# GpSimd takes half of the second tile's first-key one-hots, VectorE adds eight gathered slots in their place

## The chip, the cores and the metric

The kernel runs on one core of one Trainium2 chip. The metric is the device time of one execution in microseconds (us). Before the change the median of three runs is 3158.11 us (3154.92 to 3158.42).

## What is computed

The reference is a two-layer encoder trunk over 256 tokens of width 2048, all in fp32. Layer 0 mixes tokens by attention and an mLSTM, layer 1 by a pooling mixer, and each layer ends with an expert retrieval (PEER). Only the end of that retrieval is touched:

```python
expert = jnp.take_along_axis(cand_idx, pos, axis=-1)     # 8 heads x 16 experts per token
gate = jax.nn.softmax(best, axis=-1)
...
act = gelu(einsum('tkd,td->tk', u[e], xt))
return einsum('tk,tkd->td', g * act, v[e])               # 128 rows of v per token
```

An expert's number is 128 times its first key plus its second key (128 keys each).

## The kernel before

The 256 tokens are two tiles of 128. The value rows `v` are used in two halves. The first 1024 columns are **dense**: for each token a 128 x 128 table W of weights by first and second key is made, and all of `v` is read in 128 pieces of 512 KB, each multiplied by the table (line 1607, ring of 4 buffers, loads issued by SP). The last 1024 columns are **gathered**: GpSimd issues one indirect DMA of 512 KB for each of the 2 x 128 pairs (tile, expert place), into a ring of 8 slots (line 458), and VectorE adds slot times weight to the residual `h` (`add_v`, line 1137).

Tables W come from one-hots. Each group ("quad") of 4 tokens needs two sets: the one-hot of the first key, and that of the second key times the weight. TensorE multiplies them (`spread`, line 1590) and ScalarE copies the product into W (line 731). A tile has 32 quads. For tile 0 ScalarE makes the one-hots, while the tile-1 dots run. For tile 1 VectorE does, once the dots are done: one operation of 128 x 512 for the first keys of a quad (line 1156) and four of 128 x 128 for the second keys (line 1160), into two buffers, so quad q waits until quad q-2 has been spread (semaphore `spread_mm`). This stretch is called **the window** below.

In the window TensorE also adds the first 16 gathered slots, those of tile 0, places 0 to 15, as products with a diagonal matrix (`diagonal`, line 1598), one behind every second quad. TensorE's order is: spread of an even quad, spread of the odd quad, diagonal. The list `gathered` sets the order of the gathers: the 16 of the diagonals, then tile 1 and tile 0 in turn, at the end 16 of tile 1 alone. A gather waits until the slot that it overwrites has been used: slot users are the diagonals (`diag_mm`) and then `add_v` (`vacc_done`).

Behind the window TensorE does the 128 dense pieces, VectorE the 240 `add_v`, each waiting for the last one on the same tile, and then `add_dense` (line 1169). All this happens once in each layer.

```python
for q in range(QUADS):
    one_hots(L, q)
add_diagonals(L)
for j in range(NV):
    add_v(L, j)
add_dense(L)
```

Of the kernel before, what the change touches and what calls it, by code (L numbers as in the profile page):

```python
# [16 lines left out]
ALU = mybir.AluOpType  # L17
# [3 lines left out]
P = 128  # L21
D = 2048
TB = 2
# [32 lines left out]
VD, VG = 1024, D - 1024  # L56
VH = VD // 2
VR, DR = 8, 4
HK = PH * PK
ND, DG = 16, 2  # L60
GROUPS = TB * PH
ROWS = GROUPS * PK
EVENTS = PH + 2
# [8 lines left out]
def hybrid_encoder(nc, x, consts, poolm, w_proj, w_gates, w_out, b_gate, conv_w, q_gain, k_gain,  # L72
                   ml_gain, gains, layer_scale, pool_w, wq, keys, pu0, pvg0, pvd0, pu1, pvg1, pvd1, out):
    pu, pvg, pvd = [pu0, pu1], [pvg0, pvg1], [pvd0, pvd1]
    with ExitStack() as ctx:
# [79 lines left out]
        def spare(*shape):  # L155
# [82 lines left out]
            s_mm a_ready at_mm at_ready c_mm c_ready i_mm i_ready n_mm comb_done  # L238
            y_sq y_ms y_root mo_sig hm_ready ymt_mm ymt_ready part_done part_added out_mm h_ready
            q_mm q_ready sc_done sc_free bd_ready ex_done idx_ready  # L240
            xp_ready ux_tp ux_ev ux_mm picked dot_done gelu_done w_ready st_mm st_ready hot_act hot_dve spread_mm spread_ev diag_ready diag_mm
            vd_used vacc_done dense_done acc_evac
            pool_mm pool_act pool_dve py_mm h1_ready fin_ready
            dve act""".split()
# [14 lines left out]
        v_got = [ctx.enter_context(nc.semaphore(f"v_got{i}")) for i in range(VR)]  # L259
        vd_got = [ctx.enter_context(nc.semaphore(f"vd_got{i}")) for i in range(DR)]  # L260

        gathered = [(0, hk) for hk in range(ND)]
        for i in range(HK - ND):
            gathered += [(1, i), (0, ND + i)]
        gathered += [(1, hk) for hk in range(HK - ND, HK)]
        NV = len(gathered) - ND

        def landed(m, ring):

            return 16 * (m // ring + 1)  # L270
# [135 lines left out]
        def _(pool):  # L406
# [39 lines left out]
            def gather_v(L, m):  # L446

                t, hk = gathered[m]
                if m >= VR + ND:
                    pool.wait_ge(s["vacc_done"], L * NV + m - VR - ND + 1)  # L450
                elif m >= VR:
                    pool.wait_ge(s["diag_mm"], L * ND + m - VR + 1)
                elif m >= 4:
                    pool.wait_ge(s["dot_done"], (L + 1) * NDOT)
                else:
                    pool.wait_ge(s["q_mm"], (L + 1) * EVENTS)
                    pool.wait_ge(s["ux_mm"], (L + 1) * NUX)
                nc.gpsimd.indirect_dma_start(  # L458
                    vslots[m % VR], None, pvg[L],
                    bass.IndirectOffsetOnAxis(idx_all[:, t * PH + hk // PK, hk % PK:hk % PK + 1], 0)  # L460
                ).then_inc(v_got[m % VR], 16)

            for L in range(LAYERS):
                for n in range(ROWS):
                    gather_u(L, n)
                for m in range(ROWS):
                    gather_v(L, m)


# [314 lines left out]
        def _(v):  # L784
# [343 lines left out]

            def add_v(L, j):

                m = j + ND
                t, hk = gathered[m]
                v.wait_ge(v_got[m % VR], L * 16 * ROWS // VR + landed(m, VR))
                if j >= 2:
                    v.wait_ge(s["vacc_done"], L * NV + (j if gathered[m - 1][0] == t else j - 1))
                acc = h[:, t, VD:D]
                vec.scalar_tensor_tensor(acc, vslots[m % VR], wv[:, t, hk:hk + 1], acc, ALU.mult, ALU.add  # L1137
                                         ).then_inc(s["vacc_done"], 1)
# [9 lines left out]
            def one_hots(L, q):  # L1148

                b = q % 2  # L1150
                if q == 0:
                    v.wait_ge(s["st_ready"], TB * L + 2)
                if q >= 2:
                    v.wait_ge(s["spread_mm"], QUADS * (TB * L + 1) + q - 1)
                ts = slice(QT * q, QT * q + QT)
                vec.tensor_tensor(goh1[:, b], iota.unsqueeze(1).to_broadcast([P, QT, P]),
                                  sT[:, 0, ts].unsqueeze(2).to_broadcast([P, QT, P]), ALU.is_equal)
                for i in range(QT):
                    t = QT * q + i
                    ins = vec.tensor_scalar(goh2[:, b, i], iota, sT[:, 1, t:t + 1], sT[:, 2, t:t + 1], ALU.is_equal, ALU.mult)  # L1160
                ins.then_inc(s["hot_dve"], 1)
# [23 lines left out]
            for L in range(LAYERS):  # L1185
# [61 lines left out]
                weigh(L, 1)  # L1247
                for q in range(QUADS):
                    one_hots(L, q)
                add_diagonals(L)  # L1250
                for j in range(NV):
                    add_v(L, j)
                add_dense(L)
            for t in range(TB):
# [5 lines left out]
        def _(pe):  # L1260
# [321 lines left out]
            def spread(L, t, q):  # L1582

                n = QUADS * t + q
                o1, o2 = (oh1, oh2) if t == 0 else (goh1, goh2)
                pe.wait_ge(s["hot_dve" if t else "hot_act"], QUADS * L + q + 1)
                if n >= 2:
                    pe.wait_ge(s["spread_ev"], TB * QUADS * L + n - 1)
                for i in range(QT):
                    ins = mm(psum[4 + q % 2][:, i * P:(i + 1) * P], o1[:, q % 2, i], o2[:, q % 2, i], start=True, stop=True)  # L1590
                ins.then_inc(s["spread_mm"], 1)

            def diagonal(L, i):

                pe.wait_ge(v_got[i % VR], L * 16 * ROWS // VR + landed(i, VR))
                pe.wait_ge(s["diag_ready"], L * ND + i + 1)
                for c in range(2):
                    ins = mm(psum[6 + c][:, 0:VG // 2], diag[:, i % DG], vslots[i % VR][:, c * VG // 2:(c + 1) * VG // 2],  # L1598
                             start=i == 0, stop=i == ND - 1)
                ins.then_inc(s["diag_mm"], 1)  # L1600

# [150 lines left out]
```

## Time and profile before

| | |
|---|---|
| median of the runs | 3158.11 us |
| profiled execution: its own time, its span | 3154.75 us, 3153.0 us |
| busy: TensorE, VectorE, GpSimd, ScalarE | 2291.8, 2180.9, 1018.4, 677.8 us |
| mean granted TensorE clock | 0.852 of full speed |
| HBM read | 1055 MB, 335 GB/s over the span |
| chain that ended last: DMA, TensorE, VectorE | 46%, 32%, 11% of the span |

The busy times are shares of different stages, so none of them tells the bound. The stretch to read is the end of each layer: the window (about 1268 to 1330 us in layer 0 and 2607 to 2669 us in layer 1) and the dense stage with its tail (to 1800 and 3139 us).

### The profile page before, as it was taken

How to read it: one execution, taken by the hardware profiler on the slowest of the kernel's cores; microseconds unless marked ns; L12 is line 12 of the kernel's file. 1: busy time of each engine (PE TensorE's matmuls, PEld its weight loads, DVE VectorE, ACT ScalarE, POOL GpSimd, SP SyncE). 2: the span in 40 equal slices, each digit the busy share in tenths (PEclk: the TensorE clock that was granted, in tenths of full speed). 3: DMA queues.
4: the chain of work that ended last, by engine and by line, in shares of the span. 5: the costliest groups of instructions: out<-in, count | busy, mean ns of one | idle time of the engine just before them, and what ended most of it. 6: DMA issues, size and time to landing. Idle time of an engine off the chain costs nothing.

```text
span 3153.0 us, 25964 instructions
## 1 busy us (share of the span) xinstructions
PE 2291.8 (73%) x9248; PEld 1702.9 (54%) x9248; DVE 2180.9 (69%) x3263; ACT 677.8 (21%) x1645; POOL 1018.4 (32%) x1028
## 2 busy tenths in 40 slices
PE   8999998487863410999999575878634109999994
PEld 4685544477762310666666345877523106666662
DVE  1341113888888999866666749888889998666667
ACT  1241110122228930300000001222289303000000
POOL 0000001323334333354444413233343333445444
PEclk9999999799985555999999787999855559999997
DMA  5433244899899999699999948998999996999998
GB/s 207 152 114 134 107 177 154 330 368 398 343 377 414 421 422 422 206 409 409 409 409 409 378 189 324 373 397 347 366 418 422 422 421 207 410 409 409 409 409 335
DMA packets 194528, 1059.08 MB, mean 336 GB/s; under 512 B 21856, under 2 KB 22240, under 8 KB 121312
## 3 DMA queue, kind: packets, MB, share of 16 engines
q0 software_dynamic: 147456, 805.37, 63.5%
q1 hardware_dynamic: 46944, 252.06, 20.2%
q8 instruction: 74, 1.21, 0.2%
q14 instruction: 54, 0.44, 0.0%
HBM read 1055.24 MB, written 2.10 MB: 335 GB/s over the span
## 4 chain that ended last, share of the span: by engine, by line
DMA 46%; PE 32%; DVE 11%; issue 4%; another core or an unknown queue 3%; POOL 2%; ACT 1%; DVEq 0%; SPq 0%; ACTq 0%; POOLq 0%
DMA xnT<-pvg,idx_all 22%; DMA arena<-pu,idx_all 21%; PE bank L1284 6%; PE bank L1524 6%; DVE arena L1111 4%; DVE h L1137 4%; PE bank L1558 3%; PE bank L1369 3%; PE bank L1565 3%; DMA arena<-pvg,idx_all 2%; PE bank L1590 2%; PE bank L1598 2%; PE low L1489 1%; PE low L1478 1%
## 5 line engine op out<-in xcount | busy, mean ns | idle before, releaser
L1111 DVE CUSTOM_DVE_ANT_0 arena<-arena,low 128x2048 f32<-128x2048 f32 x420 | 953.9, 2286 | 143.9 <-DMA arena<-pu,idx_all 142.3
L1607 PE MATMUL low<-arena 128*128 128x512 f32 x2048 | 879.6, 592 | 0.1
L443 POOL DMA_INDIRECT arena<-pu,idx_all x456 | 458.0, 1004 | 1241.6 <-DVE idx_all L1085 742.4
L1607 PEld LDWEIGHTS low<-arena 128*128 128x128 f32 x2048 | 604.7, 295 | 274.9 <-DMA arena<-pvd 1.0
L1137 DVE SCALAR_TENSOR_TENSOR h<-arena,cst,h 128x1024 f32<-128x1024 f32 x240 | 308.1, 1286 | 162.0 <-DMA arena<-pvg,idx_all 160.3
L1137 DVE SCALAR_TENSOR_TENSOR h<-xnT,cst,h 128x1024 f32<-128x1024 f32 x240 | 307.7, 1285 | 161.3 <-DMA xnT<-pvg,idx_all 158.0
L458 POOL DMA_INDIRECT arena<-pvg,idx_all x256 | 252.9, 988 | 289.6 <-DVE h L1137 207.6
L458 POOL DMA_INDIRECT xnT<-pvg,idx_all x256 | 251.7, 983 | 289.7 <-DVE h L1137 220.1
L1590 PE MATMUL bank<-arena 128*128 128x128 f32 x512 | 132.8, 441 | 201.5 <-ACT arena L719 201.5
L1558 PE MATMUL bank<-xnT,arena 128*128 128x128 f32 x1792 | 249.1, 291 | 0.0
L1524 PE MATMUL bank<-xnT,arena 128*128 128x256 f32 (+1 forms) x1280 | 232.4, 344 | 22.2 <-DMA arena<-wq 18.6
L1565 PE MATMUL bank<-cst,arena 128*128 128x128 f32 x896 | 152.1, 296 | 121.2 <-DVE cst L1120 47.0
L491 ACT ACTIVATE arena<-h 128x2048 f32<-128x2048 f32 x10 | 19.1, 1905 | 1014.5 <-DVE h L1169 946.0
L1558 PEld LDWEIGHTS bank<-xnT,arena 128*128 128x128 f32 x1792 | 235.2, 205 | 0.0
L1590 PEld LDWEIGHTS bank<-arena 128*128 128x128 f32 x512 | 114.0, 328 | 220.6 <-ACT arena L719 220.6
L1524 PEld LDWEIGHTS bank<-xnT,arena 128*128 128x128 f32 x1280 | 208.0, 196 | 44.6 <-DMA arena<-wq 19.8
L1579 PE MATMUL bank<-cst,arena 128*128 128x128 f32 x8 | 2.8, 448 | 310.5 <-DVE cst L1126 310.5
L683 ACT ACTIVATE arena<-bank 128x512 f32<-128x512 f32 x224 | 133.7, 597 | 327.0 <-PE bank L1565 320.5
L1284 PE MATMUL bank<-arena,xnT 128*128 128x512 f32 x448 | 199.9, 602 | 2.0 <-issue 1.6
L1565 PEld LDWEIGHTS bank<-cst,arena 128*128 128x128 f32 x896 | 108.0, 152 | 140.2 <-DVE cst L1120 50.2
L1579 PEld LDWEIGHTS bank<-cst,arena 128*128 128x128 f32 x8 | 1.2, 203 | 311.5 <-DVE cst L1126 311.5
L710 ACT ACTIVATE arena<-cst,arena 128x128 f32<-128x128 f32 x512 | 155.8, 389 | 0.1
(215 smaller groups left out, 2149.6 us busy)
## 6 DMA issues: line engine op xcount, KB each, us to landing
arena<-pvd SPq DMA_DIRECT2D x256, 512.0 KB
arena<-w_proj SPq DMA_DIRECT2D x22, 2048.0 KB, 7.7
arena<-wq SPq DMA_DIRECT2D x16, 2048.0 KB
arena<-w_out SPq DMA_DIRECT2D x9, 2048.0 KB, 7.7
arena<-pu,idx_all POOLq DMA_INDIRECT x512
gB<-gains SPq DMA_DIRECT2D x5, 1024.0 KB
xnT<-pvg,idx_all POOLq DMA_INDIRECT x256
arena<-pvg,idx_all POOLq DMA_INDIRECT x256
```

Of the source, the lines that this page charges most:

```text
L443: nc.gpsimd.indirect_dma_start(U[t][slot], None, pu[L], bass.IndirectOffsetOnAxis(row(n), 0)).then_inc(u_got[t][slot], 16)
L458: nc.gpsimd.indirect_dma_start(vslots[m % VR], None, pvg[L], bass.IndirectOffsetOnAxis(idx_all[:, t * PH + hk // PK, hk % PK:hk % PK + 1], ...
L683: activation(UXT[i % 2][:, 4 * b:4 * b + 4], psum[4][:, :].rearrange("p (a b) -> p a b", a=4), ACT.Copy).then_inc(s["ux_ev"], 1)
L710: ins = activation(oh[:, b, i], iota, ACT.Square, scale=-1.0, bias=sT[:, x, t:t + 1])
L1111: vec.tensor_tensor_reduce(out=u, in0=u, in1=low[:, :] if staged else xns[t], scale=1.0, scalar=0.0, op0=ALU.mult, op1=ALU.add, accum_out= ...
L1137: vec.scalar_tensor_tensor(acc, vslots[m % VR], wv[:, t, hk:hk + 1], acc, ALU.mult, ALU.add).then_inc(s["vacc_done"], 1)
L1284: ins = mm(psum[4 + t][:, :], xnT[:, HALF * hf + k, t * P:(t + 1) * P], wslot[slot][:, k], start=hf == 0 and k == 0, stop=hf == 1 and k == ...
L1524: ins = mm(psum[6][:, p_ * S + t0 * P:p_ * S + t1 * P], wq_slots[slot][:, k, p_ * P:(p_ + 1) * P], xnT[:, k, t0 * P:t1 * P], start=k == 0, ...
L1558: ins = mm(psum[5][:, i % 4 * P:(i % 4 + 1) * P], UXT[i % 2][:, c], xnT[:, c, 0:P], start=c == 0, stop=c == KC - 1)
L1565: ins = tr(psum[4][:, x * P:(x + 1) * P], UX[i % UP][:, (4 * b + x) * P:(4 * b + x + 1) * P], ident)
L1590: ins = mm(psum[4 + q % 2][:, i * P:(i + 1) * P], o1[:, q % 2, i], o2[:, q % 2, i], start=True, stop=True)
L1607: ins = mm(psum[2 * t + c][:, 0:VH], W[t][:, :, n], vdense[:, n % DR, c * VH:(c + 1) * VH], start=n == 0, stop=n == NK - 1)
```

## The change

GpSimd makes the first-key one-hots of the even quads of tile 1, as four operations of 128 x 128 (`tensor_scalar`, compare with a scalar per partition) in place of VectorE's one of 128 x 512. TensorE waits for both engines before an even quad. VectorE keeps the rest, and behind quads 3, 7, 11, ..., 31 adds one gathered slot of tile 1 (places 0 to 7). To that end the eight slots are moved forward in `gathered`, one behind every two slots for diagonals, and GpSimd issues the gathers of the window between its one-hots. The rest of the list begins with tile 0 and tile 1 in turn and ends with 8 of tile 1 alone.

```diff
-        gathered = [(0, hk) for hk in range(ND)]
+        gathered, taken = [], []
+        for i in range(ND):
+            gathered.append((0, i))
+            taken.append(2 * i + 1)
+            if i % 2:
+                n = len(gathered) - 1 - i
+                gathered.append((1, n))
+                taken.append(2 * i + 1)
...
         for i in range(HK - ND):
-            gathered += [(1, i), (0, ND + i)]
-        gathered += [(1, hk) for hk in range(HK - ND, HK)]
+            gathered += [(0, ND + i), (1, NW + i)]
+        gathered += [(1, hk) for hk in range(HK - ND + NW, HK)]
...
+            def first_one_hots(L, q):
+
+                if q == 0:
+                    pool.wait_ge(s["st_ready"], TB * L + 2)
+                if q >= 2:
+                    pool.wait_ge(s["spread_mm"], QUADS * (TB * L + 1) + q - 1)
+                for i in range(QT):
+                    t = QT * q + i
+                    ins = nc.gpsimd.tensor_scalar(goh1[:, q % 2, i], iota, sT[:, 0, t:t + 1], None, ALU.is_equal)
+                ins.then_inc(s["hot_pool"], 1)
...
-                for m in range(ROWS):
+                for m in range(VR):
+                    gather_v(L, m)
+                m = VR
+                for q in range(QUADS):
+                    if by_pool(q):
+                        first_one_hots(L, q)
+                    while m - VR < len(taken) and taken[m - VR] <= q - 2:
+                        gather_v(L, m)
+                        m += 1
+                for m in range(m, ROWS):
                     gather_v(L, m)
...
-                vec.tensor_tensor(goh1[:, b], iota.unsqueeze(1).to_broadcast([P, QT, P]),
-                                  sT[:, 0, ts].unsqueeze(2).to_broadcast([P, QT, P]), ALU.is_equal)
+                if not by_pool(q):
+                    vec.tensor_tensor(goh1[:, b], iota.unsqueeze(1).to_broadcast([P, QT, P]),
+                                      sT[:, 0, ts].unsqueeze(2).to_broadcast([P, QT, P]), ALU.is_equal)
...
                     one_hots(L, q)
+                    for j in range(NW):
+                        if taken[acc_at[j]] == q:
+                            add_v(L, j)
                 add_diagonals(L)
-                for j in range(NV):
+                for j in range(NW, NV):
                     add_v(L, j)
...
                 pe.wait_ge(s["hot_dve" if t else "hot_act"], QUADS * L + q + 1)
+                if t and by_pool(q):
+                    done = [i for i in range(QUADS) if by_pool(i)]
+                    pe.wait_ge(s["hot_pool"], len(done) * L + done.index(q) + 1)
```

`by_pool(q)` is true for even q, `NW` is 8, and `diag_at` and `acc_at` are the places of the diagonals' and the other slots in `gathered`.

**GpSimd, start of the window in layer 0.** A row stands for one instruction, or several alike; xnT and arena hold the 8 slots, gB the one-hots. Before, the eight first gathers are followed by those that wait for diagonals:

```order
L458 DMA xnT<-pvg,idx_all 128x1024 [waits ux_mm,q_mm] x4
L458 DMA arena<-pvg,idx_all 128x1024 [waits dot_done] x4
L458 DMA xnT<-pvg,idx_all 128x1024 [waits diag_mm] x4
L458 DMA arena<-pvg,idx_all 128x1024 [waits diag_mm] x4
L458 DMA xnT<-pvg,idx_all 128x1024 [waits diag_mm] x4
```

Now:

```order
L471 DMA arena<-pvg,idx_all 128x1024 [waits dot_done] x4
L484 ISA
L484 TENSOR_SCALAR gB<-cst,arena 128x128 [waits st_ready]
L484 TENSOR_SCALAR gB<-cst,arena 128x128 x3
L484 TENSOR_SCALAR gB<-cst,arena 128x128 [waits spread_mm]
L484 TENSOR_SCALAR gB<-cst,arena 128x128 x3
L471 DMA xnT<-pvg,idx_all 128x1024 [waits diag_mm]
L484 TENSOR_SCALAR gB<-cst,arena 128x128 [waits spread_mm]
L484 TENSOR_SCALAR gB<-cst,arena 128x128 x3
L471 DMA xnT<-pvg,idx_all 128x1024 [waits diag_mm]
L471 DMA xnT<-pvg,idx_all 128x1024 [waits vacc_done]
L484 TENSOR_SCALAR gB<-cst,arena 128x128 [waits spread_mm]
```

The one-hots of quad 0 stand behind four gathers. From quad 4 on there are one and two gathers in turn between the one-hots of one even quad and the next, and all of it is in one queue. The row ISA, which stands there once in the program, is a reload of GpSimd's library of operations that the build puts ahead of its first `tensor_scalar`.

**VectorE, the first quads of the window.** Before, five operations for each quad:

```order
L1156 TENSOR_TENSOR gB<-cst,arena 128x512
L1160 TENSOR_SCALAR gB<-cst,arena 128x128 x4
L1156 TENSOR_TENSOR gB<-cst,arena 128x512
L1160 TENSOR_SCALAR gB<-cst,arena 128x128 x4
L1156 TENSOR_TENSOR gB<-cst,arena 128x512
```

Now the first four quads, and the first add:

```order
L1195 TENSOR_SCALAR gB<-cst,arena 128x128 x4
L1191 TENSOR_TENSOR gB<-cst,arena 128x512
L1195 TENSOR_SCALAR gB<-cst,arena 128x128 x8
L1191 TENSOR_TENSOR gB<-cst,arena 128x512
L1195 TENSOR_SCALAR gB<-cst,arena 128x128 x4
L1171 SCALAR_TENSOR_TENSOR h<-xnT,cst,h 128x1024
```

Two operations of 128 x 512 in four quads are gone, and one add of 128 x 1024 has come.

## Rows read from the trace of the kernel before

**Rows 1.** The page's head.

```profile
span 3153.0 us, 25964 instructions
```

**Rows 2.** Busy time by stretch: from:to, length; PE, PEld, DVE, ACT, POOL busy; clock, DMA, GB/s.

```profile
1280.00:1300.00 20.00, 20.00 (x114) 14.50 (x114) 18.46 (x56) 8.49 (x17) 5.48 (x6) 1.00 0.48 136
...
1345.00:1769.00 424.00, 424.00 (x990) 291.78 (x988) 265.06 (x207) 0.00 (x0) 200.60 (x206) 1.00 1.03 409
1770.00:1800.00 30.00, 0.00 (x0) 0.00 (x0) 28.43 (x23) 0.00 (x0) 16.81 (x17) 0.55 0.87 346
```

**Rows 3.** Timeline at the end of the layers: start us, length us, engine, line, operation.

```profile
1699.45 70.12 PE L1607 MATMUL low<-arena 128*128 128x512 f32 x163
...
1778.48 5.45 DVE L1137 SCALAR_TENSOR_TENSOR h<-xnT,cst,h 128x1024 f32<-128x1024 f32 x4
...
1795.14 5.45 DVE L1137 SCALAR_TENSOR_TENSOR h<-arena,cst,h 128x1024 f32<-128x1024 f32 x4
1800.51 2.48 DVE L1169 TENSOR_TENSOR h<-low,h 128x512 f32<-128x512 f32 x4
...
3133.93 5.45 DVE L1137 SCALAR_TENSOR_TENSOR h<-arena,cst,h 128x1024 f32<-128x1024 f32 x4
```

**Rows 4.** The chain that ended last, inside the window.

```profile
1283.25 1.78 PE bank L1590 x16
1285.04 1.72 PE bank L1598 x4
1286.76 2.00 PE bank L1590 x16
1288.76 1.72 PE bank L1598 x4
```

**Rows 5.** Timeline inside the window, VectorE and GpSimd; in brackets idle before and its releaser.

```profile
1284.18 0.69 DVE L1156 TENSOR_TENSOR gB<-cst,arena 128x512 f32<-128x512 f32 x1 [0.37 <-PE bank L1590]
1284.79 1.11 DVE L1160 TENSOR_SCALAR gB<-cst,arena 128x128 f32<-128x128 f32 x4
1285.82 0.68 DVE L1156 TENSOR_TENSOR gB<-cst,arena 128x512 f32<-128x512 f32 x1
...
1287.03 0.94 POOL L458 DMA_INDIRECT xnT<-pvg,idx_all  x1 [2.54 <-PE bank L1598]
```

**Rows 6.** Timeline at the start of the window in both layers, GpSimd and TensorE.

```profile
1268.74 0.94 POOL L458 DMA_INDIRECT arena<-pvg,idx_all  x1 [0.31 <-issue]
1269.95 3.78 PE L1590 MATMUL bank<-gB 128*128 128x128 f32 x16 [2.33 <-DVE gB L1160]
1269.98 1.32 POOL L458 DMA_INDIRECT arena<-pvg,idx_all  x1 [0.30 <-issue]
...
2608.76 3.78 PE L1590 MATMUL bank<-gB 128*128 128x128 f32 x16 [2.33 <-DVE gB L1160]
2608.80 1.32 POOL L458 DMA_INDIRECT arena<-pvg,idx_all  x1 [0.30 <-issue]
```

**Rows 7.** Groups of instructions: count, busy us, mean ns of one, idle before.

```profile
L1160 DVE TENSOR_SCALAR gB<-cst,arena 128x128 f32<-128x128 f32 x256 | 71.2, 342 | 0.0
L1137 DVE SCALAR_TENSOR_TENSOR h<-arena,cst,h 128x1024 f32<-128x1024 f32 x240 | 308.1, 1286 | 162.0 <-DMA arena<-pvg,idx_all 160.3
L1126 DVE TENSOR_TENSOR cst<-cst 128x128 f32<-128x128 f32 x4 | 1.2, 290 | 0.8 <-ACT cst L667 0.8
L1156 DVE TENSOR_TENSOR gB<-cst,arena 128x512 f32<-128x512 f32 x64 | 44.0, 688 | 13.1 <-PE bank L1590 8.1 <-ACT arena L697 3.0
L1742 POOL MEMSET const-float32-0.0<- 128x1 f32 x1 | 0.1, 99 | 0.2 <-issue 0.2
L458 POOL DMA_INDIRECT xnT<-pvg,idx_all x256 | 251.7, 983 | 289.7 <-DVE h L1137 220.1 <-PE bank L1598 46.8 <-issue 22.8
L710 ACT ACTIVATE arena<-cst,arena 128x128 f32<-128x128 f32 x512 | 155.8, 389 | 0.1
L543 ACT ACT_TABLE_LOAD x6 | 7.7, 1283 | 0.1
```

More of the change, by code:

```diff
@@ L59 @@
 HK = PH * PK
-ND, DG = 16, 2
+ND, DG, NW = 16, 2, 8
 GROUPS = TB * PH
@@ L240, in hybrid_encoder @@
             q_mm q_ready sc_done sc_free bd_ready ex_done idx_ready
-            xp_ready ux_tp ux_ev ux_mm picked dot_done gelu_done w_ready st_mm st_ready hot_act hot_dve spread_mm spread_ev diag_ready diag_mm
+            xp_ready ux_tp ux_ev ux_mm picked dot_done gelu_done w_ready st_mm st_ready hot_act hot_dve hot_pool spread_mm spread_ev diag_ready diag_mm
             vd_used vacc_done dense_done acc_evac
@@ L260, in hybrid_encoder, with by_pool @@
         vd_got = [ctx.enter_context(nc.semaphore(f"vd_got{i}")) for i in range(DR)]
-        gathered = [(0, hk) for hk in range(ND)]
-        for i in range(HK - ND):
-            gathered += [(1, i), (0, ND + i)]
-        gathered += [(1, hk) for hk in range(HK - ND, HK)]
-        NV = len(gathered) - ND
+        gathered, taken = [], []
[6 more added lines that the diff above has]
+                taken.append(2 * i + 1)
+        diag_at = [m for m, (t, hk) in enumerate(gathered) if t == 0]
+        for i in range(HK - ND):
+            gathered += [(0, ND + i), (1, NW + i)]
+        gathered += [(1, hk) for hk in range(HK - ND + NW, HK)]
+        acc_at = [m for m in range(len(gathered)) if m not in diag_at]
+        NV = len(acc_at)
+        def by_pool(q):
+            return q % 2 == 0
         def landed(m, ring):
@@ L448, in gather_v @@
                 t, hk = gathered[m]
-                if m >= VR + ND:
-                    pool.wait_ge(s["vacc_done"], L * NV + m - VR - ND + 1)
+                if m >= VR and m - VR in diag_at:
+                    pool.wait_ge(s["diag_mm"], L * ND + diag_at.index(m - VR) + 1)
                 elif m >= VR:
-                    pool.wait_ge(s["diag_mm"], L * ND + m - VR + 1)
+                    pool.wait_ge(s["vacc_done"], L * NV + acc_at.index(m - VR) + 1)
                 elif m >= 4:
@@ L1129, in add_v @@
             def add_v(L, j):
-                m = j + ND
+                m = acc_at[j]
                 t, hk = gathered[m]
                 v.wait_ge(v_got[m % VR], L * 16 * ROWS // VR + landed(m, VR))
-                if j >= 2:
-                    v.wait_ge(s["vacc_done"], L * NV + (j if gathered[m - 1][0] == t else j - 1))
+                same = [i for i in range(j) if gathered[acc_at[i]][0] == t]
+                if same:
+                    v.wait_ge(s["vacc_done"], L * NV + same[-1] + 1)
                 acc = h[:, t, VD:D]
@@ L1593, in diagonal @@
             def diagonal(L, i):
-                pe.wait_ge(v_got[i % VR], L * 16 * ROWS // VR + landed(i, VR))
+                m = diag_at[i]
+                pe.wait_ge(v_got[m % VR], L * 16 * ROWS // VR + landed(m, VR))
                 pe.wait_ge(s["diag_ready"], L * ND + i + 1)
                 for c in range(2):
-                    ins = mm(psum[6 + c][:, 0:VG // 2], diag[:, i % DG], vslots[i % VR][:, c * VG // 2:(c + 1) * VG // 2],
+                    ins = mm(psum[6 + c][:, 0:VG // 2], diag[:, i % DG], vslots[m % VR][:, c * VG // 2:(c + 1) * VG // 2],
                              start=i == 0, stop=i == ND - 1)
```

## The prediction

> **What bounds the kernel now.** The profiled execution took 3154.75 us for a span of 3153.0 [rows 1], 3.4 below the median of the runs (3158.11). Two layers end in the same way, so I read one and double it. I began with the busy times by stretch, because the shares over the whole span mix stages. In the window TensorE is busy all of the time and the DMA engines half of it, at 136 GB/s; in the dense stage TensorE is busy 424.00 of 424 us and DMA is full at 409 GB/s; from 1770 TensorE does nothing and DMA still moves data [rows 2]. So three limits follow one another. The timeline at the end shows the last: the dense products stop at 1699.45 + 70.12 = 1769.6, and `add_v` goes on until `add_dense` at 1800.5, a tail of 31 us that waits for gathered slots alone [rows 3]. Twelve adds of this tail, all on tile 1, take 1795.14 - 1778.48 = 16.66 us, or 1.39 each [rows 3].
>
> So a gather that is moved out of the tail into the half-empty DMA time of the window is worth 1.39 us, if the window doesn't get longer by it. Whatever lengthens the window moves the whole dense stage back, since TensorE has no gap there to catch up in.
>
> What bounds the window is read from the chain of waits: it lies on TensorE, spread of two quads 1.78 or 2.00, diagonal 1.72, nothing else [rows 4]. One pair of quads is 3.50 in its short form. The 2.00 holds 0.22 of waiting for VectorE. VectorE itself is close behind: it waits only 0.37 for TensorE in the piece shown [rows 5].
>
> **The change part by part.**
>
> *Eight slots leave the tail.* 8 x 1.39 = 11.1 us less per layer. The eight that go are of the tail's tile-1 run, where each add waits for the one before. The DMA time for eight gathers more in the window is there: at half load some 30 us of 62 are free, and eight gathers need 8 x 1.28 (0.524 MB at 409 GB/s) = 10.3.
>
> *VectorE.* It loses 16 operations of 128 x 512; started back to back they count 0.60 each (1284.79 - 1284.18 [rows 5], 0.688 alone [rows 7]), in all 9.8 us. It gains 8 adds of 1.286 [rows 7], 10.3 us. In four quads that is 1.2 off and 1.3 on. The total costs nothing, as TensorE covers it; without that cover it would cost 0.5. The even quads become 0.60 shorter, so I expect the 0.22 on TensorE to go: seven times in the window, 1.5 us less per layer.
>
> *GpSimd's operation.* The trace of before holds no such operation, so its time t has to be bounded. From below: one element costs GpSimd 0.099 in a memset [rows 7], and 128 elements at VectorE's pace, (0.688 - 0.290)/384 per element [rows 7], 0.13; together 0.24. From above the nearest row of GpSimd itself is a gather's issue, 0.98, though that is another kind of work; the nearest row of this work is ScalarE's one-hot operation, 0.389 [rows 7]. VectorE's own operation on the same shape, also a compare with a scalar per partition, takes 0.342 [rows 7]. I take 0.34, the row with the same operation and size, and keep 0.24 and 0.98 as ends. Four operations are then 1.37 us.
>
> *The start of the window.* GpSimd comes to quad 0 only behind its four gathers that wait for the dots. The last of them is issued from 1269.98 to 1271.30, while TensorE spreads quad 0 at 1269.95 already; layer 1 shows the same, 2610.12 against 2608.76 [rows 6]. So TensorE would start at 1271.30 + 1.37 = 1272.7, which is 2.7 us late in each layer. Everything behind it is moved by that. (Ends: 2.3 at t = 0.24, 5.3 at 0.98.)
>
> *Two gathers between two one-hots.* A gather occupies GpSimd for 1.24, from one start to the next (1269.98 - 1268.74 [rows 6]). The slots free up with the end of a diagonal (1286.76 [rows 4]) and the gather starts at 1287.03 [rows 5], 0.27 later. Where two stand in a row, the next one-hots are done 0.27 + 2 x 1.24 + 1.37 = 4.12 behind that diagonal, and TensorE wants them after its next pair, 3.50: 0.6 us late. In the order now this happens seven times in the window, so 4.3 us per layer. Where one gather stands, 0.27 + 1.24 + 1.37 = 2.9 is in time. The add that frees the second slot costs nothing more: VectorE does it while TensorE does the diagonal. (Ends: 4t - 0.75 per time, 0.2 at t = 0.24; at 0.98 the single gathers come late as well.)
>
> *The library reload ahead of the first one-hot.* It stands in GpSimd's queue behind the eighth gather, once. No row shows one; the nearest is ScalarE's load of a function table, 1.28 [rows 7]. I take 1.3, with 0 as the lower end. The Trainium skill (GPSIMD Engine Reference, section Instruction dispatch) states some 6 us for the first call into freshly loaded code, with no instruction for it in a profile. By that figure the sum below would be 4.7 higher, about 3153. No run here shows it yet.
>
> *Edits that cost nothing.* The waits that TensorE, VectorE and GpSimd gain are single semaphores whose work is counted above. SP's dense loads wait for nothing new. The tail's order (tile 0 first) keeps the tiles alternating.
>
> *Sum.* Per layer: -11.1 + 2.7 + 4.3 - 1.5 = -5.6. Two layers -11.2, with the reload -9.9. Against the profiled execution 3144.9, against the median **3148.2**. With t as the only unknown a layer comes to -16.5 + 32t, so every 0.1 us of t is worth 6.4 us of the kernel, and the gain is gone at t = 0.5.
>
> **The rivals.** About 6.3 us (0.2%) is what a measurement of this kernel can tell from no change.
>
> *GpSimd is quick.* At t = 0.24 two layers come to -17.7: 3140.4. For it speaks only that an operation of one element is short; against it that a scalar per partition has to be fetched too.
>
> *GpSimd eats the gain.* With t between 0.40 and 0.58 the lateness at the seven double gathers and the start give it all back: at t = 0.5, 3158 - 1 + 1.3 = 3158. ScalarE's 0.389 shows that an engine can be slower than VectorE at this, and its place is the queue of GpSimd in the window. A dear reload leads here as well.
>
> *VectorE and GpSimd hold each other up (slower).* If the two cannot be in the same memory path at once, their operations in the window take turns. In four quads VectorE then has 16 x 0.257 (1.03 for four, 1285.82 - 1284.79 [rows 5]) + 2 x 0.60 + 1.29 = 6.6, and GpSimd 8 x 0.34 = 2.7: 9.3, where four quads take 7.22 now (two of 3.50 and 3.72 [rows 4]). That is 2.1 us eight times, 17 per layer, and with the start, 2.7, against 11.1 a loss of 8.6: 3158.1 + 17.2 + 1.3 = 3177. It decides from 1.05 us of mutual waiting in four quads on. Against it: a gather issued in the middle of VectorE's operations takes 0.94 [rows 5], no more than the mean of all, 0.98 [rows 7]. But issuing a gather is not reading a tile.
> The Trainium skill speaks for this one (SBUF — State Buffer, section Who interferes with whom): VectorE and GpSimd share a port pair, held exclusively for a whole instruction by a VectorE instruction in a two-port mode, or with two SBUF inputs against a GpSimd instruction that reads SBUF. By that rule the adds and most one-hot operations here would count. The trace of before, with no GpSimd arithmetic in it, neither shows nor excludes it for these operations.
>
> *The change doesn't do what it says:* the early adds could wait for their slots. I see no room for it: each is gathered two pairs or more ahead, 7 us, and a gather of 1.28 at half load lands long before.
>
> **How the numbers follow.** The forecast, 3142 to 3152, has a chance of 0.36; quick GpSimd (below that) 0.08; gain eaten (3152 to 3164) 0.27; slower 0.29, of which something over half lies below 3174, as only a part of the turns need be taken. So faster by over 0.2% 0.44, within 0.2% 0.27, slower 0.29. The likeliest single case is 3148. For the range I take 3140 as the low end, GpSimd's lower bound, and 3174 as the high end, which leaves out full turns, t above 0.65 and all that is beyond, some 0.13; 0.03 lies below.
>
> **What would show it.** In the profile after: `tensor_scalar` on GpSimd at starts 0.3 to 0.4 apart; the first spread about 2.7 us later behind the dots than before, in layer 0 later by the reload; the chain in the window with GpSimd in it once in four quads, for about 0.6; the window some 5.5 us longer in each layer; DMA in the window at 50% more; a tail of about 20 us in place of 31, with four adds at 1.39 apart less in each of two groups. The prediction is wrong if GpSimd's operations are spaced 0.5 or more, if VectorE's 0.342 and 1.286 grow in the window (the turns), or if the tail does not shrink by eight adds.

## The result, and the profile after

The changed kernel takes 3199.22 us (median of four runs, 3194.68 to 3201.85) against 3157.42 for the kernel before (four runs, 3154.92 to 3158.42): a ratio of 1.0135, 95% interval 1.0119 to 1.015. It is 42 us slower, where 10 us faster was forecast, and above the range. The profiled execution took 3197.32 us for a span of 3195.5.

Below, "the window of a layer" is measured from the end of the dots to the first dense product: from ScalarE's 128 x 128 activation that closes the dots to the first matmul of L1649 (L1607 before). The timeline of the kernel before has both ends of it for layer 0:

```profile
1266.02 0.31 ACT L667 ACTIVATE cst<-cst 128x128 f32<-128x128 f32 x1 [135.59 <-DVE cst L1111]
...
1329.93 5.31 PE L1607 MATMUL low<-arena 128*128 128x512 f32 x12
```

That is 63.9 us (63.5 in layer 1). After, the timeline of the changed kernel shows the window's ends and the tail:

```profile
1263.94 0.31 ACT L700 ACTIVATE cst<-cst 128x128 f32<-128x128 f32 x1 [136.07 <-DVE cst L1144]
...
1359.12 3.17 PE L1649 MATMUL low<-arena 128*128 128x512 f32 x7
...
1779.71 19.05 PE L1649 MATMUL low<-arena 128*128 128x512 f32 x44
...
1808.90 5.45 DVE L1171 SCALAR_TENSOR_TENSOR h<-xnT,cst,h 128x1024 f32<-128x1024 f32 x4
1814.45 5.45 DVE L1171 SCALAR_TENSOR_TENSOR h<-arena,cst,h 128x1024 f32<-128x1024 f32 x4
1819.82 2.48 DVE L1204 TENSOR_TENSOR h<-low,h 128x512 f32<-128x512 f32 x4
```

The window is now 95.2 us (96.1 in layer 1): 31.3 and 32.6 longer. The tail runs from 1779.71 + 19.05 = 1798.8 to `add_dense` at 1819.8, so 21 us where it was 31 [rows 3]; of the adds of tile 1 alone, two groups of four are left at its end where before there were four. So per layer the tail gave back about 10 us of the 11.1 that were forecast (9.9 in layer 0, 10.5 in layer 1), the window took 32, and two layers of 21 to 22 make the 42 us.

Where the window's time went is read from TensorE's group in it (the groups of instructions from 1262 to 1365: count, busy us, mean ns, idle before them):

```profile
L1631 PE MATMUL bank<-gB 128*128 128x128 f32 x256 | 38.2, 312 | 26.5 <-issue 24.6 <-DVE gB L1195 1.9
```

TensorE waited 26.5 us for one-hots; before, its chain had no wait but the 0.22 at an even quad [rows 4]. The profile puts 24.6 of it down to "issue". TensorE waits for two semaphores there, and the later one is GpSimd's, as the next view shows. It is the timeline of the changed kernel, with the start of the window and then one round of four quads:

```profile
1267.90 0.97 POOL L471 DMA_INDIRECT arena<-pvg,idx_all  x1 [0.30 <-issue]
1268.99 2.37 POOL L484 TENSOR_SCALAR gB<-cst,arena 128x128 f32<-128x128 f32 x4
1271.45 3.75 PE L1631 MATMUL bank<-gB 128*128 128x128 f32 x16 [5.92 <-issue]
...
1311.30 1.03 POOL L471 DMA_INDIRECT xnT<-pvg,idx_all  x1 [0.16 <-issue]
1312.47 2.76 POOL L484 TENSOR_SCALAR gB<-cst,arena 128x128 f32<-128x128 f32 x4
1315.38 1.03 POOL L471 DMA_INDIRECT xnT<-pvg,idx_all  x1 [0.16 <-issue]
1316.71 0.94 POOL L471 DMA_INDIRECT xnT<-pvg,idx_all  x1 [0.30 <-issue]
1317.68 3.99 POOL L484 TENSOR_SCALAR gB<-cst,arena 128x128 f32<-128x128 f32 x4
1319.44 1.27 DVE L1171 SCALAR_TENSOR_TENSOR h<-arena,cst,h 128x1024 f32<-128x1024 f32 x1
1321.77 2.02 PE L1631 MATMUL bank<-gB 128*128 128x128 f32 x16 [2.70 <-issue]
1321.84 1.03 POOL L471 DMA_INDIRECT arena<-pvg,idx_all  x1 [0.17 <-issue]
```

Three things are to be seen. In this round GpSimd is never idle for anything but its own issue: gather, one-hots, two gathers, one-hots, from 1311.30 to 1321.84. So its queue has become the bound, and four quads take 10.54 us where they took 7.22 [rows 4]. (Other rounds of the window are longer; the last section has them.) TensorE starts at 1321.77, 0.1 behind the end of GpSimd's one-hots (1317.68 + 3.99 = 1321.67); the 2.70 of "issue" is this wait. And the four operations are not always the same length: 2.37 at the window's start, where VectorE is idle but for the first 0.15 us; 2.76 beside VectorE's one-hots; 3.99 where an add of VectorE (1319.44) lies in them.

One more wait ties GpSimd here. The even quads all use the same one of the two buffers, so their one-hots also wait for the spread of the even quad before. VectorE's second-key one-hots for the quad of 1312.47, which wait for the same spread, start at 1312.41. So without the single gather ahead of it that group could hardly have started sooner; behind two gathers the queue comes last. No run separates the queue from this buffer.

The instructions of line L484 in the window of layer 0 (minimum/median/maximum ns), and the groups of the whole run that answer to [rows 7], say the same:

```profile
L484 POOL TENSOR_SCALAR gB<-cst,arena x64: 590/622/1686, 1269.0 to 1354.8; 128x128 f32<-128x128 f32 x64
L484 POOLq MODIFY_POOL_CONFIG  x2: 42/42/43, 1268.9 to 1268.9; - x2
```

```profile
L484 POOL TENSOR_SCALAR gB<-cst,arena 128x128 f32<-128x128 f32 x128 | 101.1, 801 | 9.6 <-PE bank L1631 7.8
L1195 DVE TENSOR_SCALAR gB<-cst,arena 128x128 f32<-128x128 f32 x256 | 78.4, 384 | 60.7 <-PE bank L1631 57.7 <-ACT arena L730 3.0
L1171 DVE SCALAR_TENSOR_TENSOR h<-xnT,cst,h 128x1024 f32<-128x1024 f32 x240 | 307.7, 1285 | 164.5 <-DMA xnT<-pvg,idx_all 158.6
```

GpSimd's operation takes 0.59 us at the least and 0.80 in the mean; VectorE's one-hot operation grew from 0.342 [rows 7] to 0.384; the add of 1.286 did not grow. VectorE waits 57.7 us for TensorE's spreads: it has time to spare and no longer bounds anything.

The chain of waits in the window (start, length, what) shows the same round from the other side:

```profile
1315.33 1.14 PE bank L1631 x8
...
1318.43 1.09 DVE gB L1195 x4
1319.53 2.25 issue
```

It leaves TensorE, goes over VectorE's one-hots, and then has a piece of 2.25 without a name. By the timeline GpSimd is at its one-hots in that piece (to 1321.67); the chain, which came over VectorE, doesn't name them. A chain with such a piece once in four quads has to be read together with the timeline of the other engine that TensorE waits for.

### The profile page after: what moved, and what is told of

Its sections match the earlier page's. It is cut to its first block, busy times and chain, and to the rows that moved or that the text cites. A ratio compares the mean times of both kernels' runs of the same rounds, so it can differ in the third digit from the quotient of the medians.

```text
span 3195.5 us, 26062 instructions
## 1 busy us (share of the span) xinstructions
PE 2310.0 (72%) x9248; PEld 1712.8 (54%) x9248; DVE 2168.0 (68%) x3231; ACT 677.9 (21%) x1645; POOL 1124.1 (35%) x1156
## 4 chain that ended last, share of the span: by engine, by line
DMA 46%; PE 31%; DVE 13%; issue 4%; POOL 2%; another core or an unknown queue 2%; ACT 1%; DVEq 0%; SPq 0%; ACTq 0%; POOLq 0%
DMA arena<-pu,idx_all 21%; DMA xnT<-pvg,idx_all 14%; DMA arena<-pvg,idx_all 10%; PE bank L1322 6%; PE bank L1562 6%; DVE arena L1144 5%; PE bank L1596 3%; PE bank L1407 3%; DVE h L1171 3%; PE bank L1603 2%; DVE gB L1195 2%; PE bank L1631 2%; PE low L1527 2%; PE low L1516 1%
## 5 line engine op out<-in xcount | busy, mean ns | idle before, releaser
L456 POOL DMA_INDIRECT arena<-pu,idx_all x456 | 458.3, 1005 | 1238.3 <-DVE idx_all L1118 741.4
L1649 PE MATMUL low<-arena 128*128 128x512 f32 x2048 | 879.6, 592 | 0.1
L1649 PEld LDWEIGHTS low<-arena 128*128 128x128 f32 x2048 | 604.7, 295 | 274.9 <-DMA arena<-pvd 0.9
L434 POOL DMA_INDIRECT arena<-pu,idx_all x56 | 55.8, 997 | 292.9 <-PE bank L1603 290.5
```

Of the source, the lines that this page charges most:

```text
L456: nc.gpsimd.indirect_dma_start(U[t][slot], None, pu[L], bass.IndirectOffsetOnAxis(row(n), 0)).then_inc(u_got[t][slot], 16)
L1649: ins = mm(psum[2 * t + c][:, 0:VH], W[t][:, :, n], vdense[:, n % DR, c * VH:(c + 1) * VH], start=n == 0, stop=n == NK - 1)
```

## The experiments

Two theories stood after the result. **Theory A, price and queue:** GpSimd's operation costs 0.59 us and not 0.34, so that eight of them and three gathers in a row take longer than four quads of TensorE. **Theory B, hold-up:** VectorE and GpSimd hold each other up, and that is what makes the queue too long. Most expectations use the letters A, B and C for a question of their own, which they state. Every kernel is the changed one with the edit shown; ratios are against the kernel before on the same chip (medians 3152.26, 3153.64 and 3157.33 in the three groups of runs). The table gives the window of both layers; the rest is told below.

| kernel | time, us | ratio [95%] | window, us |
|---|---|---|---|
| before | | | 63.9, 63.5 |
| the change | 3199.22 | 1.0135 [1.0119, 1.015] | 95.2, 96.1 |
| adds only (`e1_adds_only`) | 3140.09 | 0.9958 [0.9941, 0.9975] | 67.0, 67.6 |
| GpSimd only (`e2_pool_only`) | 3180.53 | 1.0082 [1.006, 1.0103] | 74.8, 74.3 |
| every fourth quad (`e3_quarter`) | 3163.02 | 1.0029 [1.0015, 1.0042] | 77.7, 77.7 |
| no second key (`e4_no_second`) | 3189.57, one run | | 89.4, 87.2 |
| memset (`e5_memset`) | 3138.86, one run | | 65.2, 65.7 |
| four adds (`e6_four_adds`) | 3150.18 | 0.9989 [0.9978, 1.0] | 65.8, 66.3 |
| ScalarE's one-hots (`e7_scalar_hots`) | 3139.85 | 0.996 [0.9946, 0.9974] | 66.9 in layer 0 |
| GpSimd two quads ahead (`e8_ahead`) | 3142.23 | 0.9966 [0.9953, 0.9978] | 67.6, 67.2 |
| a constant (`e9_constant`) | 3195.74, one run | | 91.4, 93.9 |

**One part of the change at a time: the adds.** VectorE makes all one-hots again and keeps the eight early adds.

```diff
-            return q % 2 == 0
+            return False
```

> VectorE makes all one-hots again; the eight slots stay in the window. Theory A (GpSimd's operation, 0.59 us alone and up to 1.7 beside VectorE, stands in one queue with the gathers and bounds the window): the window falls from 95 us to about 66 (60 before, and VectorE has eight adds of 1.28 more, of which TensorE's slack covers half), the tail keeps its eight adds less; about 6 us less per layer than the kernel before, 3145, or 0.4% faster. Theory B (the early adds and the gathers between the quads hold the window up): the window stays above 85 us and the time above 3180.

Measured: 0.4% faster than before. In the timeline a round of four quads goes from one add to the next (1293.34 to 1301.04, 7.70 us), and VectorE is the bound by a little: TensorE waits 0.53 for it.

```profile
1293.34 1.28 DVE L1171 SCALAR_TENSOR_TENSOR h<-xnT,cst,h 128x1024 f32<-128x1024 f32 x1
1293.37 2.66 POOL L471 DMA_INDIRECT arena<-pvg,idx_all  x1 [1.79 <-PE bank L1640]
1298.01 1.16 PE L1631 MATMUL bank<-gB 128*128 128x128 f32 x8 [0.53 <-DVE gB L1195]
1301.04 1.27 DVE L1171 SCALAR_TENSOR_TENSOR h<-xnT,cst,h 128x1024 f32<-128x1024 f32 x1
```

The window grew by 3.1 and 4.1 us, the tail shrank by 10 in each layer. So the moved adds by themselves give back nearly what the prediction said, and without GpSimd's one-hots there is no loss.

**The other part alone: GpSimd's one-hots without the moved adds.**

```diff
-ND, DG, NW = 16, 2, 8
+ND, DG, NW = 16, 2, 0
...
-            if i % 2:
+            if i % 2 and NW:
```

> GpSimd makes the first-key one-hots of the even quads, but no slot is moved: only the 16 gathers for diagonals and no add stand in the window. Theory A: four quads take two groups of about 2.8 us and two gathers of 1.24, with their waits some 9 us where before 7.2, so the window is about 76 us in place of 60 and no gain in the tail pays for it: about 3190, 1% slower than before. Theory B: without early adds the window is as before, within 2 us, and the time within 0.2% of before. With the whole change at 11 us for four quads, what is left over 9 is the price of the add and the third gather.

Measured: 0.8% slower than before (3180.53, where 3190 was expected), with one gather only between two groups of one-hots. GpSimd's timeline:

```profile
1294.19 1.03 POOL L471 DMA_INDIRECT xnT<-pvg,idx_all  x1 [0.16 <-issue]
1295.36 2.76 POOL L484 TENSOR_SCALAR gB<-cst,arena 128x128 f32<-128x128 f32 x4
...
1299.45 2.77 POOL L484 TENSOR_SCALAR gB<-cst,arena 128x128 f32<-128x128 f32 x4
```

A pair of quads takes 4.09 (1295.36 to 1299.45), 8.18 for four, and GpSimd is full. There is no add in this window, and the group still takes 2.76 and not 2.37. The window is 11 us longer: 3.6 at the start and 0.96 in each of eight rounds. As an estimate, with groups of 2.37 a round would take 8.18 - 0.78 = 7.40, and the eight rounds would cost 1.4 us in place of 7.7. So even without adds the hold-up has most of the rounds' part.

The two parts don't add up. The adds alone are worth -12 us, GpSimd's one-hots alone cost 28, and together they cost 42 and not 16: with both in the window each second group has an add in it and the queue has a third gather.

**Half of GpSimd's work.** GpSimd makes the one-hots of every fourth quad.

```diff
-            return q % 2 == 0
+            return q % 4 == 0
```

> GpSimd makes every fourth quad's first-key one-hots only, the eight slots stay in the window. Theory A: GpSimd then has one group of 2.4 to 4 us and three gathers of 1.24 in four quads, 6.1 to 7.7, about TensorE's 7.2; the window is 62 to 68 us and the tail's 11 us per layer remain for the most part: 3140 to 3155. If only the share of turns between VectorE and GpSimd counted, and not the queue, half of the 32 us would remain: about 3170. Theory B: as the whole change, about 3199.

Measured: 0.3% slower, above what price and queue allowed (3140 to 3155) and below the 3170 for turns alone. GpSimd is no longer full (it waits 1.34 for the diagonal ahead of the gather at 1299.53, and its one-hots stand behind that gather), and yet the window is 14 us longer. The timeline shows why:

```profile
1291.79 3.63 POOL L484 TENSOR_SCALAR gB<-cst,arena 128x128 f32<-128x128 f32 x4
1292.44 1.36 DVE L1195 TENSOR_SCALAR gB<-cst,arena 128x128 f32<-128x128 f32 x4
1295.51 2.02 PE L1631 MATMUL bank<-gB 128*128 128x128 f32 x16 [1.26 <-DVE gB L1195]
...
1300.50 3.63 POOL L484 TENSOR_SCALAR gB<-cst,arena 128x128 f32<-128x128 f32 x4
```

In this order every group lies beside an add and takes 3.63, VectorE's four operations beside it take 1.36 where they take 1.11 [rows 5], and a round takes 8.72. TensorE starts 0.09 behind the end of GpSimd's group (1291.79 + 3.63 = 1295.42), and its wait of 1.26 is just what the group takes over 2.37. So theory A alone doesn't do: the hold-up has a price of its own.

**Less of VectorE beside GpSimd.** VectorE's second-key operations are cut to one column.

```diff
-                for i in range(QT):
-                    t = QT * q + i
-                    ins = vec.tensor_scalar(goh2[:, b, i], iota, ...)
+                t = QT * q
+                ins = vec.tensor_scalar(goh2[:, b, 0, 0:1], iota[:, 0:1], ...)
```

> The whole change, but VectorE leaves out the second-key one-hots of tile 1 (one column of one operation is kept for the signal), so W of tile 1 is not what it should be. What is left on VectorE beside GpSimd in the window: 16 operations of 128 x 512 and 8 adds per layer. Theory A with mutual hold-up: GpSimd's groups without an add beside them fall from 2.76 us to the 2.37 seen when VectorE was idle, the groups beside an add from 3.99 to about 3.4 and keep one operation of over 1 us; four quads take 9 to 9.5 us in place of 10.5, the window is about 85 us in place of 95. Rival C (GpSimd's longer operations are its own, VectorE's 128 x 128 operations don't matter): 2.76 and 10.5 stay.

Measured: 3189.57, with a window of 89.4 and 87.2 where about 85 was expected, and in the timeline of GpSimd and VectorE a round of 9.77 (from 1300.36 to the next group beside an add at 1310.12):

```profile
1300.36 3.34 POOL L484 TENSOR_SCALAR gB<-cst,arena 128x128 f32<-128x128 f32 x4
1300.79 1.27 DVE L1171 SCALAR_TENSOR_TENSOR h<-xnT,cst,h 128x1024 f32<-128x1024 f32 x1
1305.03 2.57 POOL L484 TENSOR_SCALAR gB<-cst,arena 128x128 f32<-128x128 f32 x4
```

The group without an add fell from 2.76 to 2.57 and not to 2.37, as VectorE's operation of 128 x 512 still lies in it; the one with an add fell from 3.99 to 3.34. So VectorE's one-hot operations hold GpSimd up by some tenths, the add by most of a microsecond; and a VectorE with nearly nothing to do does not help, since GpSimd's queue stays the bound.

**An operation that reads nothing.** GpSimd writes a constant over the same 128 x 128, with the same queue, waits and signals.

```diff
-                    ins = nc.gpsimd.tensor_scalar(goh1[:, q % 2, i], iota, sT[:, 0, t:t + 1], None, ALU.is_equal)
+                    ins = nc.gpsimd.memset(goh1[:, q % 2, i], 1.0)
```

> The whole change, but GpSimd's four operations are memsets of the same 128 x 128 tiles (all ones), which read nothing, so W of tile 1 is not what it should be. If it is GpSimd's reading that waits for an add of VectorE, no memset is longer than the others beside an add, and with a price of 0.15 to 0.3 us each (one element costs 0.1) GpSimd is in time: four quads at 7.7, as with the adds alone, the window about 66 us, the time about 3145. If a GpSimd operation of any kind waits, one memset beside each add is still over 1 us long and VectorE's 128 x 128 operations still grow from 0.34 to 0.38 in the mean.

Measured: 3138.86, 14.8 less than the median of the kernel before (whose sixteen runs lie between 3148.71 and 3161.02), and a window only 1.3 us longer than before (2.2 in layer 1). Its timeline:

```profile
1291.95 0.85 POOL L484 MEMSET gB<- 128x128 f32 x4
1293.09 1.27 DVE L1171 SCALAR_TENSOR_TENSOR h<-xnT,cst,h 128x1024 f32<-128x1024 f32 x1
1293.29 1.89 POOL L471 DMA_INDIRECT arena<-pvg,idx_all  x1 [0.49 <-PE bank L1640]
1295.18 0.85 POOL L484 MEMSET gB<- 128x128 f32 x4
1299.10 0.83 POOL L484 MEMSET gB<- 128x128 f32 x4
```

Four operations take 0.85, and a round is 7.14 (1291.95 to 1299.10), TensorE's own pace again. So the change's order of work (gathers between one-hots, waits for both engines, adds in the window) costs next to nothing; what costs is how long GpSimd needs for the operation, by itself and held up. Of the 128 memsets 52 lie beside VectorE's operation of 128 x 512, which has two inputs, and those take 0.19 to 0.31, the others 0.19 to 0.33: so that operation doesn't hold up GpSimd's writing. For the adds this run can't tell, since none of the memsets overlaps one.

**A constant in place of the scalar per partition.** One guess for the length was that each operation fetches its scalar.

```diff
-                    ins = nc.gpsimd.tensor_scalar(goh1[:, q % 2, i], iota, sT[:, 0, t:t + 1], None, ALU.is_equal)
+                    ins = nc.gpsimd.tensor_scalar(goh1[:, q % 2, i], iota, 5.0, None, ALU.is_equal)
```

> The changed kernel, in which GpSimd's operation of 128 x 128 compares with one constant in place of the scalar per partition (it reads iota alone). This leaves out that tile 1's first-key one-hots of the even quads depend on the keys. Theory A: the scalar per partition, fetched by each operation, is what makes it 0.59 us where VectorE needs 0.34; then the first group, with VectorE idle, takes 1.4 us or less in place of 2.37, and the window (dots' end to first dense product) shortens from 95 us to about 75, the kernel to about 3160. Theory B: the price is that of reading and writing 128 x 128 elements on GpSimd; then the first group takes 2.2 to 2.4 again, the groups beside an add about 4, the window stays at 90 to 95, and the kernel at 3185 to 3200.

Measured: 3195.74, as theory B of this run has it, and GpSimd's groups at the window's start, beside one-hots and beside an add:

```profile
1272.72 2.30 POOL L484 TENSOR_SCALAR gB<-cst 128x128 f32<-128x128 f32 x4
...
1315.03 2.81 POOL L484 TENSOR_SCALAR gB<-cst 128x128 f32<-128x128 f32 x4
...
1320.45 3.64 POOL L484 TENSOR_SCALAR gB<-cst 128x128 f32<-128x128 f32 x4
```

2.30 where it was 2.37: the scalar is worth 0.02 per operation. The operation costs 0.58 for reading, comparing and writing 128 elements per partition, against 0.21 for writing them. How much of it is a fixed price of each operation no run shows; one operation of 128 x 512 in place of four was not tried.

**Can the relief of VectorE be had in another way?** In the adds-only kernel VectorE bounds the window by a little, so two kernels take one quad in four (quads 2, 6, ..., 18) from VectorE, two quads ahead, into tile 0's buffer, which is free by then: one on ScalarE (square of the difference, then relu of one minus it), one on GpSimd. The core of the two edits:

```diff
-            return q % 2 == 0
+            return q % 4 == 2 and q < 20
...
+                    if q % 4 == 0 and by_pool(q + 2):
+                        first_one_hots(L, q + 2)
...
+                    ins = activation(oh1[:, b, i], iota, ACT.Square, scale=-1.0, bias=sT[:, 0, t:t + 1])
+                activation(flat, flat, ACT.Relu, scale=-1.0, bias=1.0).then_inc(s["hot_pool"], 1)
```

```diff
-                    ins = nc.gpsimd.tensor_scalar(goh1[:, q % 2, i], iota, sT[:, 0, t:t + 1], None, ALU.is_equal)
+                    ins = nc.gpsimd.tensor_scalar(oh1[:, q // 4 % 2, i], iota, sT[:, 0, t:t + 1], None, ALU.is_equal)
```

> ScalarE, not GpSimd, makes the first-key one-hots of quads 2, 6, 10, 14 and 18, ahead of time into its own buffers of tile 0 (a square and a ReLU: four operations of 0.39 and one of 0.6), VectorE all others; the eight slots stay in the window. Theory A: nobody stands in the gathers' queue and VectorE is relieved by five operations of 0.6, so the window is 2 to 3 us shorter than with the adds alone, about 63 us: some 8 us per layer less than before, about 3141. Theory B: no faster than before, as the adds are what costs.

> GpSimd makes the first-key one-hots of quads 2, 6, 10, 14 and 18 only, up to two quads ahead into ScalarE's buffers of tile 0, so no one-hot waits for a spread two quads back; VectorE all others; the eight slots stay in the window. If GpSimd's cost is its lateness on TensorE's path, the five quads cost nothing and relieve VectorE: the window is at most that of the adds alone (64 us), 3136 to 3140. If VectorE and GpSimd hold each other up, VectorE loses by GpSimd's reads what it gains by 0.6 less: five times 1 us or more per layer longer than the adds alone, 3145 to 3155. The first one-hots still stand behind the four gathers of the start, but quad 2 isn't needed before 6 us later.

Measured: 3139.85 and 3142.23, neither to be told from the adds alone. With ScalarE the window was expected at 63 and came to 66.9; with GpSimd it came to 67.6, and the time lies between the two forecasts. The timeline shows a circle of two waits:

```profile
1298.38 1.16 PE L1636 MATMUL bank<-gB 128*128 128x128 f32 x8 [0.42 <-DVE gB L1198]
...
1299.58 0.69 DVE L1194 TENSOR_TENSOR gB<-cst,arena 128x512 f32<-128x512 f32 x1 [0.42 <-PE bank L1636]
```

VectorE has 0.6 less to do, but then waits 0.42 for the buffer that TensorE's spread two quads back frees, and TensorE waits as long for VectorE; a round stays at 7.70. With GpSimd two quads ahead no wait for GpSimd is left, and the hold-up is seen alone: its group takes 2.71, VectorE's eight operations beside it 2.33 in place of 2.21, and a round is 7.83.

```profile
1300.10 2.71 POOL L485 TENSOR_SCALAR arena<-cst,arena 128x128 f32<-128x128 f32 x4
...
1301.09 2.33 DVE L1196 TENSOR_SCALAR gB<-cst,arena 128x128 f32<-128x128 f32 x8
```

So even with five quads off TensorE's path GpSimd's one-hots gain nothing here.

**Fewer adds.** Four moved slots in place of eight, one-hots all on VectorE (`by_pool` as in the adds-only kernel).

```diff
-ND, DG, NW = 16, 2, 8
+ND, DG, NW = 16, 2, 4
...
-            if i % 2:
+            if i % 4 == 3:
```

> VectorE makes all one-hots; four slots instead of eight are moved into the window, one add behind every eight quads. With eight, four quads take 7.70 us, bound by VectorE, where 7.22 before. With four, VectorE has 0.64 us of adds for four quads: about 7.2, no longer than before, and the tail loses 4 x 1.39 = 5.6 us per layer: about 11 us less than before in all. So no better than the eight adds (13 less), within 3 us. If an add costs more than its own 1.28 in the window, four are better than eight.

Measured: 3.5 us less than before (ratio 0.9978 to 1.0), so not within 3 of the eight adds' 12. The window grew by 1.9 and 2.8, and the tails shrank by 4.8 and 5.7: 4.7 - 10.5 = -5.8, inside the interval's 0 to -7. Half the adds give half the gain or less.

Of the kernels that make all one-hots, adds-only is the fastest, together with the two that can't be told from it: 0.4% faster than the kernel before, where the change as a whole is 1.35% slower.

## Why the prediction was wrong, step by step

**The eight slots out of the tail (-11.1 per layer): held but for 1 us.** The tail fell from 31 to 21 us, and the adds-only run returned 12 us in all with only this part.

**GpSimd's operation (t = 0.34): this step failed.** The prediction took VectorE's duration for the same operation; GpSimd's is 0.59 with nothing beside it. The bounds, 0.24 to 0.98, held it. The memset, the nearest thing to the row of GpSimd from which the lower bound was made, takes 0.21 at this size.

**The formula behind it failed as well.** The prediction let t work at two places only, the start and the seven double gathers, 32t per layer. But GpSimd's whole round has to fit into TensorE's 7.22: three gathers and eight operations. At 0.34 they do, 3 x 1.24 + 2.7 = 6.4; from t = 0.44 on they don't, and every group is late. The text said for the upper end alone that single gathers come late too, and put no price to it. With the gaps of the round shown above (gathers 1.17, 1.33 and 0.97 from start to start, groups 2.37 + 0.16 each), GpSimd alone needs 8.53.

**The hold-up, a rival at 0.29, stood at nothing in the sum, and is the largest part of the miss.** The round is 10.54 and not 8.53: 0.4 for the group beside one-hots (2.91 for 2.53, start to next start) and 1.6 for the group beside an add (4.16 for 2.53). One of the four operations then lasts up to 1.69 in place of 0.59, 1.1 longer, most of the add's 1.27. The rival had VectorE and GpSimd take turns for everything; in the runs the add and the operation of 128 x 512 count most, VectorE's one-input operations little (0.62 in the median beside them alone), and writing beside the operation of 128 x 512 not at all. The rival also left out the three gathers that stand in GpSimd's queue, so its own 3177 came out too low. The rule of the Trainium skill that spoke for this rival (SBUF — State Buffer, section Who interferes with whom) says that a VectorE instruction with two SBUF inputs collides with a GpSimd instruction that reads SBUF and not with one that only writes, and that the shared ports are locked by one of the two, the order of issue deciding which one waits. The traces agree on the first: 1.69 against 0.59 for the operation that reads, 0.19 to 0.31 for memsets beside the operation of 128 x 512. On the second, the add of 1319.44 starts 0.01 behind the end of a GpSimd operation and takes its usual 1.27; GpSimd's next one, begun at 1319.41, ends only 0.38 behind the add.

The prediction weighed this low because a gather's issue took 0.94 in the middle of VectorE's one-hots. The same trace has gathers that were not undisturbed. In the timeline of the kernel before, just behind the window, four that begin during a single add take 1.62 to 1.93, one of them here:

```profile
1348.84 1.28 DVE L1137 SCALAR_TENSOR_TENSOR h<-arena,cst,h 128x1024 f32<-128x1024 f32 x1 [0.95 <-DMA arena<-pvg,idx_all]
1349.01 1.93 POOL L458 DMA_INDIRECT xnT<-pvg,idx_all  x1 [0.30 <-issue]
```

Beside adds that follow each other without a gap others took 0.94 all the same, so this was a hint and no proof.

**Sum of a layer, an estimate.** The start is 3.6 later (first spread 7.5 behind the dots in place of 3.9; 2.7 was forecast, and 3.7 at t = 0.59). The round shown above is 3.32 longer; eight times that is 26.6, of which price and queue make 1.31 x 8 = 10.5 and the hold-up 2.0 x 8 = 16. Together 30.2 of the 31.3 measured in layer 0. By price and queue alone, with the 10 that the tail gave back, the layer would lose 3.6 + 10.5 - 10 = 4, and the kernel 8; with the hold-up 40, of 42 measured. Against the forecast's own terms, price and queue then make some 17 of the 52 us by which it was off, the hold-up some 32. This split takes one round for all eight, and they aren't alike (last section): 10.05 to 12.15 in the middle, the longer ones with a lower clock, and less at the end. The runs show its parts (2.76 without any add, 7.14 a round with memsets), but none has the price without any hold-up.

**VectorE's relief (-1.5): not seen.** The 0.22 at the even quads went into waits on GpSimd, and where VectorE was relieved without GpSimd, the buffer two quads back took its place.

**The reload (1.3, or 6 by the Trainium skill): nothing.** The two rows of it take 0.04 each, and the first operation starts at 1268.99, 0.12 behind the gather's end. TensorE waits 5.92 at the start of layer 0 and, without a reload, 5.84 in layer 1. The Trainium skill (GPSIMD Engine Reference, section Instruction dispatch) states some 6 us for the first call into freshly loaded code; here the measurement decides, and nothing of that size is there.

**DMA in the window.** Half as much again was forecast; the share was 0.47 from 1303 to 1333 (last section), against 0.48 before [rows 2]: 24 gathers in 95 us are no more per us than 16 in 64.

## What to carry to other kernels

Before work is moved to another engine, add up that engine's whole round, everything in its queue between two deliveries, and compare it with the round of the engine that waits: the sum tells from which price on the helper is the bound. An operation's duration on one engine is no estimate for another: measure one, alone and beside the operations it will run next to, and take the two-input ones first. And try the parts of a change one by one, and then together: here one part was worth 0.4%, the other cost 0.8% by itself and 1.8% on top of the first.

## What the runs showed of the hardware that was not expected

A gather's issue on GpSimd, 0.94 by itself, took 2.66 and 2.57 where it began with an add of VectorE (adds-only run, 1293.37), and 1.89 where it began 0.20 behind the start of one (memset run); it held nothing up there, because GpSimd had time.

And TensorE's granted clock fell in the changed kernel's window. By stretches (PE, PEld, DVE, ACT, POOL busy; clock, DMA share, GB/s):

```profile
1280.00:1288.00 8.00, 4.49 (x22) 2.46 (x20) 5.59 (x15) 1.48 (x3) 7.50 (x9) 1.00 0.59 192
1289.00:1293.00 4.00, 4.00 (x16) 2.94 (x15) 2.87 (x9) 1.49 (x3) 3.30 (x5) 0.57 0.46 131
1303.00:1333.00 30.00, 21.17 (x112) 13.83 (x112) 20.27 (x53) 8.31 (x17) 27.13 (x32) 1.00 0.47 145
1333.00:1337.00 4.00, 4.00 (x15) 2.56 (x15) 2.97 (x9) 1.48 (x3) 3.36 (x5) 0.59 0.44 131
```

TensorE was busy 4.49 of the 8 us from 1280 at full clock (2.4 GHz). The stretches from 1289 and 1333, and two more from 1299 and 1344 (0.58 each), are for the most part at the lower level of 1.2 GHz, where before the change the piece of the window shown stood at 1.00 [rows 2]. These are the long rounds: from one group beside an add to the next, six rounds from 1284.31 to 1351.95 take 12.12, 11.20, 10.05, 10.53, 12.15 and 11.59 us, and the four over 11 are those with such a stretch. In them GpSimd waits for TensorE as well (1.62, 1.06 and 0.80 in its timeline, later 1.51, 1.04 and 0.80). On the mean they are 1.5 longer than the two others, some 6 us in the layer. That the clock makes them longer is argued from this and was not tried by itself. Nor does waiting for one-hots always lower the clock: with GpSimd's one-hots alone and with every fourth quad TensorE waits in every round too, and the clock is 1.00 over the window from 1283 on.
